# A state-space recurrence taken over chunks of four tokens instead of over single tokens

**Profiler page.** The page is one execution under the profiler, slowest core; times in us unless marked ns, Lnnn a source line. Parts: engine busy times, 40 slices in busy tenths (PEclk is TensorE's granted clock), DMA queues, the critical chain, the costliest instruction groups (busy, mean ns, idle before and its releaser), DMA issues.

```text
span 1237.5 us, 20184 instructions
## 1 busy us (share of the span) xinstructions
PE 1155.0 (93%) x7906; PEld 1047.6 (85%) x7906; DVE 801.6 (65%) x1109; ACT 562.0 (45%) x757; POOL 258.6 (21%) x195
## 2 busy tenths in 40 slices
PE   6999998889989999989859999999899689999997
PEld 6999998785689999989858999999776369999996
DVE  4766667655468988666744766666767645766665
ACT  6544345444565445565464544344311146434433
POOL 0500000230039999000100100000288800000000
PEclk9999998996999999999889999999898899999999
DMA  8645544340045555443322655545221203544540
GB/s 298 258 171 202 177 179 153 105 168 34 1 166 193 205 194 196 179 168 120 124 99 102 224 188 199 188 169 203 103 68 69 95 8 141 217 184 172 203 166 38
DMA packets 34460, 189.56 MB, mean 153 GB/s; under 512 B 3824, under 2 KB 4592, under 8 KB 18032
## 3 DMA queue, kind: packets, MB, share of 16 engines
q1 hardware_dynamic: 31968, 181.42, 40.0%
q10 hardware_dynamic: 2160, 6.50, 1.5%
q0 software_dynamic: 288, 1.05, 0.2%
HBM read 187.90 MB, written 1.05 MB: 153 GB/s over the span
## 4 chain that ended last, share of the span: by engine, by line
PE 79%; POOL 7%; DVE 5%; ACT 5%; issue 3%; DMA 1%; ACTq 0%; SPq 0%; DVEq 0%; POOLq 0%
PE ps L458 40%; PE ps L471 19%; PE ps L508 8%; PE ps L525 5%; POOL scratch L1703 4%; PE ps L543 2%; PE ps L567 2%; POOL chw L1690 1%; POOL chw L1692 1%; ACT gu_high L756 1%; DVE gu_low L1124 1%; PE ps L556 1%; DMA gu_raw<-in_wgu 1%; ACT hT_high L793 1%; PE ps L420 1%
## 5 line engine op out<-in xcount | busy, mean ns | idle before, releaser
L458 PE MATMUL ps<-hT_high,gu_high 128*128 128x256 f32 x1408 | 399.4, 284 | 5.2 <-DVE hT_low L1158 5.2
L458 PE MATMUL ps<-hT_low,gu_high 128*128 128x256 f32 x1408 | 399.1, 283 | 0.0
L458 PE MATMUL ps<-hT_high,gu_low 128*128 128x256 f32 x1408 | 399.1, 283 | 0.0
L458 PEld LDWEIGHTS ps<-hT_high,gu_high 128*128 128x128 f32 x1408 | 270.6, 192 | 9.7 <-issue 4.0
L458 PEld LDWEIGHTS ps<-hT_low,gu_high 128*128 128x128 f32 x1408 | 270.6, 192 | 3.1
L458 PEld LDWEIGHTS ps<-hT_high,gu_low 128*128 128x128 f32 x1408 | 270.7, 192 | 0.0
L818 ACT ACTIVATE gu_high<-gu_raw 128x2048 fp32r<-128x2048 f32 x86 | 164.7, 1915 | 127.4 <-PE ps L458 127.3
L1209 DVE TENSOR_TENSOR gu_low<-gu_raw,gu_high 128x2048 fp32r<-128x2048 f32 x86 | 199.9, 2324 | 20.2 <-ACT gu_high L818 20.1
L756 ACT ACTIVATE gu_high<-gu_raw 128x2048 fp32r<-128x2048 f32 x40 | 76.7, 1916 | 170.8 <-PE ps L508 131.3
L1193 DVE TENSOR_TENSOR ffn_s<-scratch,ps 128x256 f32<-128x256 f32 x88 | 36.8, 418 | 164.2 <-PE ps L458 164.2
L1124 DVE TENSOR_TENSOR gu_low<-gu_raw,gu_high 128x2048 fp32r<-128x2048 f32 x40 | 94.7, 2368 | 74.5 <-ACT gu_high L756 74.4
(11 more groups left out here) (214 smaller groups left out, 1925.7 us busy)
## 6 DMA issues: line engine op xcount, KB each, us to landing
gu_raw<-in_wgu SPq DMA_DIRECT2D x126, 1024.0 KB, 4.8
dn_raw<-in_wdn SPq DMA_DIRECT2D x88, 512.0 KB, 5.2
x<-in_x SPq DMA_DIRECT2D x2, 512.0 KB, 5.1
gu_raw<-in_wgu SPq DMA_DIRECT2D x2, 512.0 KB, 6.8
scratch<-in_glu ACTq DMA_DIRECT2D x1, 1024.0 KB, 6.9
chw<-in_biasM ACTq DMA_DIRECT2D x1, 1024.0 KB, 4.8
out_x<-scratch SPq DMA_DIRECT2D x4, 256.0 KB, 2.4
s5in<-in_s5in ACTq DMA_DIRECT2D x1, 768.0 KB, 6.9
```

Of the source, the lines that this page charges most:

```text
L458: i = nc.tensor.matmul(bank(4 + 2 * w + h)[:, 0:SEQ], gu[pw_][:, sl, o:o + P], hT[px][:, k, :], start=(pw_, px, k) == (0, 0, 0), stop=(pw_ ...
```

**Starting point.**

| | before |
|---|---|
| median of 3 runs | 1234.69 us (1232.1 to 1239.67) |
| the profiled execution, its own time | 1239.51 us |
| its span in the profile | 1237.5 us |
| busy TensorE (PE), VectorE (DVE), ScalarE (ACT), GpSimd (POOL) | 1155.0, 801.6, 562.0, 258.6 us |
| chain that ended last | PE 79%, POOL 7%, DVE 5%, ACT 5% |
| stretch 884 to 992 us: busy PE, DVE, ACT, POOL | 90.88, 74.62, 16.35, 85.74 us of 108 us |
| granted TensorE clock there and in the 22 us before it | 0.91, 1.00 |

**Computes.**

```python
def s5_branch(u, lam_re, lam_im, log_dt, b_re, b_im, c_re, c_im, d_skip, glu_w, glu_b):
    ...
    bu_re = jnp.einsum('bsgp,gnp->bsgn', uf, bb_re)
    bu_im = jnp.einsum('bsgp,gnp->bsgn', uf, bb_im)
    a_re = jnp.broadcast_to(ab_re, (1, S_) + ab_re.shape)
    a_im = jnp.broadcast_to(ab_im, (1, S_) + ab_im.shape)

    def combine(l, r):
        ar_l, ai_l, br_l, bi_l = l
        ar_r, ai_r, br_r, bi_r = r
        return (ar_r * ar_l - ai_r * ai_l,
                ar_r * ai_l + ai_r * ar_l,
                ar_r * br_l - ai_r * bi_l + br_r,
                ar_r * bi_l + ai_r * br_l + bi_r)

    _, _, x_re, x_im = lax.associative_scan(combine, (a_re, a_im, bu_re, bu_im), axis=1)
    y = (jnp.einsum('bsgn,gpn->bsgp', x_re, c_re.astype(f32))
         - jnp.einsum('bsgn,gpn->bsgp', x_im, c_im.astype(f32)))
    y = y.reshape(B_, S_, S5_WIDTH) + d_skip.astype(f32) * u.astype(f32)
    y = jax.nn.gelu(y)
    y = y * jax.nn.sigmoid(y @ glu_w.astype(f32) + glu_b.astype(f32))
    return y.astype(u.dtype)
...
def cd_mixer(h, w_in, lam_re, ...):
    proj = h @ w_in
    u, q, k, v = jnp.split(proj, [S5_WIDTH, S5_WIDTH + MOBA_WIDTH, S5_WIDTH + 2 * MOBA_WIDTH], axis=-1)
    y_s5 = s5_branch(u, ...)
    ...
    y_mb = moba_attention(heads(q), heads(k), heads(v))
    return jnp.concatenate([y_s5, y_mb], axis=-1) @ w_out
```

**Change tried.** The tokens of u are written in four blocks of 64: block b holds the tokens 4s + b. The state is kept only at the ends of 64 chunks of four tokens. The input to a chunk's state is summed on TensorE from four weights B, each multiplied by a power of the decay (`bb(k, part)`, 128 matmuls of 64 columns). The modulation, the two scans and the turning back then run over 64 chunks x 4 tiles x 4 blocks in single instructions of 1024 elements; a row of decays with zeros at the starts (`mag_row`) restarts the scan. The output of each token is summed from what the chunk's earlier state gives (`cc(part, h)`, C times a power, 128 matmuls of 63 columns) and from what the tokens of the chunk give to each other (`lag`, 64 small weights, built on the fly from B and C by 8 transposes and 64 matmuls, then 64 matmuls of 256 to 64 columns). GpSimd makes the powers, the four B and the four C well ahead, and has two sums of 1024 elements left in the stage, the last of them being the sum of the demodulation. The tables of angles shrink from 16 x 256 to 1024 columns. The order on TensorE becomes: projection 0, transposes, projection 1, lag weights, projection 2, inputs of the states, projections 3 to 7, output.

```diff
@@ -45,6 +45,8 @@
 N_NORM = 7
 S5_TILES = 16
 TWO_PI = 2 * math.pi
+S5_T = 4
+S5_C = SEQ // S5_T
 C1 = 6.28125
 C2 = 0.0019350051879882812
 C3 = TWO_PI - C1 - C2
...
@@ -156,8 +157,20 @@
             return scratch[:, at[0] - n:at[0]]
 
         postw = scratch[:, 0:2 * D].rearrange("p (t n) -> p t n", t=TT)
-        tabS = scratch[:, TABLES:TABLES + S5_TILES * SEQ].rearrange("p (j t) -> p j t", t=SEQ)
-        tabC = scratch[:, TABLES + S5_TILES * SEQ:].rearrange("p (j t) -> p j t", t=SEQ)
+        wide = scratch[:, TABLES:TABLES + 2 * S5_TILES * SEQ]
+        tabS, tabC = (wide[:, 1024 * k:1024 * (k + 1)].rearrange("p (q c) -> p q c", q=4) for k in range(2))
+
+        def bb(k, part):
+            n = 2 * k + part
+            block = wide[:, 2048 + 512 * n:2560 + 512 * n] if n < 6 else bb_tail[:, n - 6, :]
+            return block.rearrange("p (c m) -> p c m", c=4)
+
+        def cc(part, h):
+            block = (s5in[:, 0:1024] if (part, h) == (1, 1)
+                     else wide[:, 5120 + 1024 * (2 * part + h):6144 + 1024 * (2 * part + h)])
+            return block.rearrange("p (j k m) -> p j k m", j=8, k=S5_T)
+
+        lag = s5in[:, 1024:1536].rearrange("p (c l m) -> p c l m", c=4, l=S5_T)
 
         rB = scratch[:, TABLES - 2304:TABLES - 2048]
         squares = scratch[:, 5632:5632 + 2048].rearrange("p (k n) -> p k n", k=4)
...
@@ -666,43 +687,61 @@
             transposes(5)
             project(2, 0, 5, True)
             broadcast_rinv(4, 7)
+            pe.wait_ge(s["bb_ready"], 4 * S5_T)
+            for part in range(2):
+                for c in range(4):
+                    i = nc.tensor.transpose(bank(4 + part)[:, c * P:(c + 1) * P], bb(0, part)[:, c, :], ident[:, :])
+            i.then_inc(s["bT_psum"], 1)
             project(2, 1, 5, True)
+            pe.wait_ge(s["cc_ready"], 1)
+            pe.wait_ge(s["bT_ready"], 1)
+            for c in range(4):
+                for first in (True, False):
+                    for part in range(2):
+                        for q in range(4):
+                            j = 4 * c + q
+                            rhs = (c_raw[:, part, j, :] if first
+                                   else cc(part, j // 8)[:, j % 8, 0:S5_T - 1, :].rearrange("p k m -> p (k m)"))
+                            a0 = c * P + (0 if first else 32)
+                            i = nc.tensor.matmul(bank(6)[32 * q:32 * q + 32, a0:a0 + (32 if first else 96)],
+                                                 b_state[:, part, c, 32 * q:32 * q + 32], rhs,
+                                                 start=part == 0, stop=part == 1)
+            i.then_inc(s["lag_psum"], 1)
+            project(2, 2, 5, True)
             wait_unit(pe, 2, 1)
-            pe.wait_ge(s["bb_ready"], 4)
-
-            def s5_in(j):
-
-                c, q = j // 4, j % 4
-                if j >= 2:
-                    pe.wait_ge(s["s5_mod"], 2 * (j - 1))
-                r0 = slice(32 * q, 32 * q + 32)
+            pe.wait_ge(s["lag_ready"], 1)
+            pe.wait_ge(s["rB_ready"], 5)
+            for c in range(4):
                 for part in range(2):
-                    i = nc.tensor.matmul(bank(4 + j % 2)[:, part * SEQ:(part + 1) * SEQ],
-                                         bb[r0, part, c, :, :].rearrange("p g n -> p (g n)"),
-                                         uT[r0, c, :], start=True, stop=True)
-                i.then_inc(s["bu_done"], 1)
-
-            def s5_out(j):
-
-                c, q = j // 4, j % 4
-                pe.wait_ge(s["s5_dem"], 2 * (j + 1))
-                out = bank(6, 2)[32 * q:32 * q + 32, c * SEQ:(c + 1) * SEQ]
-                r = j % 2
-                terms = [(0, dC[:, r, 0, :]), (2, dS[:, r, 1, :]), (1, dS[:, r, 0, :]), (1, dC[:, r, 1, :])]
-                for k, (w, z) in enumerate(terms):
-                    i = nc.tensor.matmul(out, cc[:, w, j, :], z, start=k == 0, stop=k == 3)
+                    for b in range(S5_T):
+                        for q in range(4):
+                            r0 = slice(32 * q, 32 * q + 32)
+                            i = nc.tensor.matmul(
+                                bank(4 + q)[:, part * SEQ + c * S5_C:part * SEQ + (c + 1) * S5_C],
+                                bb(S5_T - 1 - b, part)[r0, c, :], uT[r0, c, b * S5_C:(b + 1) * S5_C],
+                                start=b == 0, stop=b == S5_T - 1)
+            i.then_inc(s["bu_done"], 1)
+            for v in range(3, 8):
+                project(2, v, 5, v < 6)
+            pe.wait_ge(s["s5_mod"], 4)
+            for c in range(4):
+                out = bank(6 + c // 2)[:, c % 2 * SEQ:(c % 2 + 1) * SEQ]
+                for l in range(S5_T):
+                    for q in range(4):
+                        r0 = slice(32 * q, 32 * q + 32)
+                        nc.tensor.matmul(out[r0, l * S5_C:SEQ], lag[r0, c, l, :], uT[r0, c, 0:SEQ - l * S5_C],
+                                         start=l == 0, stop=False)
+                if c == 0:
+                    pe.wait_ge(s["s5_dem"], 2)
+                for b in range(S5_T):
+                    for part, X in ((0, s5P4), (1, s5P1)):
+                        for q in range(4):
+                            j = 4 * c + q
+                            i = nc.tensor.matmul(
+                                out[32 * q:32 * q + 32, b * S5_C + 1:(b + 1) * S5_C],
+                                cc(part, j // 8)[:, j % 8, b, :], X[:, q, c * S5_C:(c + 1) * S5_C - 1],
+                                start=False, stop=(b, part) == (S5_T - 1, 1))
                 i.then_inc(s["y_done"], 1)
-
-            pe.wait_ge(s["cc_ready"], 1)
-            s5_in(0)
-            s5_in(1)
-            for j in range(S5_TILES):
-                if j + 2 < S5_TILES:
-                    s5_in(j + 2)
-                if j % 2 == 0 and j < 12:
-                    v = 2 + j // 2
-                    project(2, v, 5, v // 2 != 3)
-                s5_out(j)
             wait_unit(pe, 2, 7)
             for o in range(4):
                 for k in range(4):
...
@@ -1084,7 +1126,15 @@
                     gu_high(MIX_ITEM[2] + v + 2)
                 else:
                     evacuate(2, v, vM[:, :, (v % 2) * SEQ:(v % 2 + 1) * SEQ])
-            act.wait_ge(s["s5_scan"], 2 * S5_TILES)
+                if v == 0:
+                    act.wait_ge(s["cc_ready"], 1)
+                    act.wait_ge(s["bT_psum"], 1)
+                    nc.scalar.activation(chw[:, 4:8, :], bank(4, 2), ACT.Copy).then_inc(s["bT_ready"], 1)
+                if v == 1:
+                    act.wait_ge(s["lag_psum"], 1)
+                    nc.scalar.activation(lag.rearrange("p c l m -> p (c l m)"), bank(6), ACT.Copy) \
+                      .then_inc(s["lag_ready"], 1)
+            act.wait_ge(s["s5_dem"], 2)
             act.dma_start(biasM, a["biasM"]).then_inc(s["biasM_loaded"], 16)
...
@@ -1491,42 +1542,53 @@
             norm_rows(5)
 
 
-            dve.wait_ge(s["trig"], 8)
-
-            def both(tab, j):
-                return tab[:, j, :].unsqueeze(1).broadcast_to([P, 2, SEQ])
-
-            def s5_modulate(j):
-                dve.wait_ge(s["bu_done"], j + 1)
-                if j >= 2:
-                    dve.wait_ge(s["s5_scan"], 2 * (j - 1))
-                bu = bank(4 + j % 2).rearrange("p (h s) -> p h s", h=2)
-                nc.vector.tensor_tensor(pc[:, j % 2, :, :], bu, both(tabC, j), ALU.mult) \
-                  .then_inc(s["s5_mod"], 1)
-                nc.vector.tensor_tensor(pw[:, j % 2, :, :], bu, both(tabS, j), ALU.mult) \
-                  .then_inc(s["s5_mod"], 1)
-
             row_scale(4, 7)
             for v in range(2):
-                evacuate(2, v, uT[:, 2 * v:2 * v + 2, :])
-            s5_modulate(0)
-            for j in range(S5_TILES):
-                if j + 1 < S5_TILES:
-                    s5_modulate(j + 1)
-                dve.wait_ge(s["zin_ready"], 2 * (j + 1))
-                if j >= 2:
-                    dve.wait_ge(s["s5_dem"], 2 * (j - 1))
+                dve.wait_ge(s["proj_done"], UNITS[2] + v + 1)
                 for h in range(2):
-                    nc.vector.tensor_tensor_scan(zz[:, j % 2, h, :],
-                                                 s5s["mag"][:, j:j + 1].broadcast_to([P, SEQ]),
-                                                 pc[:, j % 2, h, :], 0.0, ALU.mult, ALU.add) \
-                      .then_inc(s["s5_scan"], 1)
-                v = j // 2 + 1
-                if j % 2 == 0 and 2 <= v < 6:
-                    evacuate(2, v, (qM, kM)[v // 2 - 1][:, 2 * (v % 2):2 * (v % 2) + 2, :])
-                elif j % 2 == 0 and 6 <= v < 8:
-                    gu_low(MIX_ITEM[2] + v + 2)
-            dve.wait_ge(s["y_done"], S5_TILES)
+                    i = nc.vector.tensor_tensor(in_time(uT[:, 2 * v + h, :]),
+                                                bank(v % 4)[:, h * SEQ:(h + 1) * SEQ].rearrange("p (s b) -> p s b", b=S5_T),
```

(229 more changed lines are left out.)

**Predicted.** GpSimd was taken to pace the 107 us stage. Transposes 1, lag weights 8, projections 34.6, state inputs 13, tail 5 and output 24 made 86 us, 21 less: 1213 us, range 1197 to 1234.

**After the run.** Faster: a run takes 3.8% less time than it did.

The kernel with the change takes 1186.37 us (median of 4 runs, 1184.87 to 1191.62) where the kernel before took 1233.39 us in the same runs (1231.9 to 1239.67): a ratio of 0.9617, 95% interval 0.9572 to 0.9662, 47 us less. The forecast was 1213 us, at most 1234 and at least 1197 us.

The account below looks back on a forecast made before the run.

Parts of the forecast that it names:

- GpSimd sets the pace.: Stage from projection 1's end to the last output sum, 107 us: GpSimd's products and sums, about 88 us over 16 tiles, bound it.
- The new matmuls overlap partly.: New small matmuls on TensorE, four positions in turn: taken to overlap partly, 46 us in all; their sizes were the open point.
- Lag weights: Term of the stage's sum: building the lag weights was put at about 8 us.
- state inputs: Term of the stage's sum: the matmuls for the state inputs were put at about 13 us.
- the output at 24: Term of the stage's sum: the output after projection 7 and the tail was put at about 24 us.
- The sign had been in the trace: Small matmuls before: two 32-row tiles side by side took 1.14 us, one 32-column tile 1.91, each 8 records; so neighbours overlap.
- A tail of 5 us behind projection 7.: Stage's end: VectorE's and GpSimd's work still running after projection 7 was put at about 5 us before the output.
- VectorE's chain hides behind projections 3 to 7: After the state inputs: VectorE's chain and GpSimd's last sum, 33 us with weight splits, mostly hidden by projections 3 to 7.
- The six projections: Term of the stage's sum: six projections on TensorE at 5.76 us each, 34.6 us.
- The 768 records might not overlap and cost 80 us, 1248 us.: Rival for 384 new matmuls: 0.1 us a record, 80 us not 46, stage 13 us later; slower by over 1%: 0.07.
- the transposes: Term of the stage's sum: transposes counted from 884.3 us on at 1 us.

**Why the prediction was wrong.**

The direction was right, but the forecast gain was less than half of what came: about 21 us forecast, 47 measured. Some 20 of the 47 us come from the element work that left GpSimd and VectorE. The larger rest, the main cause of the measured outcome, is that TensorE's own small matmuls in the recurrence fell from 46.4 us (their cost at full clock) to 20.7 us, because the new ones run on the array's four 32-wide positions side by side. They are not fewer: 384 in place of 96, on 30592 columns of moving operand in all in place of 24576. With the same 384 matmuls in another order, one position at a time, the kernel took 1227.3 us beside 1238.6 us for the kernel before: a ratio of 0.9925 instead of 0.9617, and the stage, from the end of projection 1 to the end of the output, took 98.4 us instead of 57.9. There the granted clock fell as well; at full clock these matmuls would have come to about 45 us, an estimate from the records of that run, nearly the cost of the old ones.

- **"GpSimd sets the pace."** This step was half right. GpSimd was busy for 85.74 of the stage's 108 us and stood on the chain of waits, but TensorE was busy for 90.88 us there and waited for GpSimd only 11.9 us. With GpSimd's work cut to a quarter the kernel gained 16 us, 12.3 of them in the stage, and TensorE was then busy for 64.00 of 64 us while projections stood between the tiles. With VectorE's cut as well the kernel gained 20.8 us and the stage took 87.3 us, near TensorE's floor of 81.0. Of the 19.7 us that the stage lost by that, 11.0 are waits of TensorE (16.3 us before, 5.3 then) and 8.6 are the same work done at a higher granted clock (90.6 us busy at 0.90, 82.0 at 0.98). So the element work was worth some 20 us and no more. The prediction did not size the old small matmuls at all; at 1.85 us for a tile's output and 1.05 for its input they were 46.4 us, as much as it gave to the new ones. Leaving the small matmuls at their old cost leads to just the 20 us or so that were forecast.
- **"The new matmuls overlap partly."** This is the step that failed, as three terms of the sum. Lag weights were put at 8 us and took 1.96; state inputs at 13 and took 7.30; the output at 24 and took 11.5, of which 2.1 us were pauses in issue. Together 24 us too much. The sign had been in the trace, and was read too low: two tiles of 32 rows side by side took 1.14 us for 8 records, which the prediction held against 1.91 us for another shape (a 32-column tile); one such tile of 32 rows alone takes 1.05 us for its 4 records, so the second came almost free. At the same granted clock of 1.00, 64 records of 63 columns took 1.02 us in turn over four positions and 3.07 us one position at a time. The Trainium skill, "TensorE: Matmul & The Clock Gate", Part 3 (packing small matmuls), says that matmuls in different 32-wide tiles of the array run concurrently, and gives 3.07 times for four row tiles of 512 columns. The traces agree that they do; the factor here is 3.0 for four column tiles of 63 columns, and about 2.2, an estimate, for four row tiles of 64 columns.
- **"A tail of 5 us behind projection 7."** There was none. Projection 7 ended at 925.52, its output matmuls began at once, and the first one that reads GpSimd's last sum began at 926.73, 0.6 us after that sum was done. That VectorE's chain hides behind projections 3 to 7 was right: from the end of the inputs to that sum it took 31.8 us (33 forecast, with the weight splits), and with the last sum on VectorE, 3 us shorter, the ratio was 0.965 beside 0.962, no difference. The six projections cost 37.1 us instead of 34.6; 1.9 us of that are waits for their weights' low parts while VectorE was in the chain (the chain of waits runs through VectorE's splits from 902 to 919 us).
- **"The 768 records might not overlap and cost 80 us, 1248 us."** Run in that way they cost about 59 us for lag weights, inputs and output together, part of it at the lower clock, and 1227 us. It is the right rival, and the order of the loops decides it.

The sum closes. The forecast's terms made 85.6 us; less 24.2 for the matmuls that overlapped, less the tail of 5, less 1 for the transposes (they run ahead of projection 1, outside the stage), and with 2.5 more for the projections, they are the 57.9 us measured. From the kernel before it is 107.0 us, less 19.7 us that end when the element work is small (87.3), less 25.7 us by which the small matmuls shrank, less 3.7 us of waits and small rests. By the estimate of 45 us for the new matmuls unpacked, nearly all of the 25.7 us comes from packing and not from the shorter matmuls. The old scheme with its own matmuls packed was not run, so what packing alone would have given there stays open.

**What to carry to other kernels.**

When the chain of waits names a slow engine, look at what the next engine's busy time in the same stretch is before pricing the removal: here TensorE was busy 91 of 108 us, and taking three quarters of GpSimd's work away alone was worth 16 us. Small matmuls are to be costed by position, not by count: 384 of them with the four positions innermost in the loop took 21 us, and 59 us with the position further out (about 45 at full clock, an estimate), the same instructions on the same data. When an algorithm is restructured, work out the time of each engine in the stage before and after, the fast engines too, and let the largest set each of the two: the gain is their difference.

**What the runs showed that was not expected.**

**The clock fell under a busy TensorE.** While the input matmuls (32 of 128 rows, 64 columns) ran one position at a time, TensorE was busy for 24.00 of 24.00 us, by records whose ends are modelled, and the granted clock was 0.50, the lower of its two levels, 1.2 GHz. With the four positions in turn the same matmuls ran at 1.00. In both kernels a projection at full clock, 2.4 GHz, had run just before. It did not fall under every matmul run in that way: the lag weights and the first 13 us of the output, one position at a time as well, ran at 1.00. The Trainium skill, "TensorE: Matmul & The Clock Gate", Part 1, lists the low level as that of an idle engine; here the records show no idle time, and the measurement decides.

**The same GpSimd sum took 2.40 and 4.30 us.** Both are 1024 elements from SBUF. The first ran beside VectorE products that read PSUM, the second (921.85 to 926.15) beside a weight split of VectorE with two SBUF inputs (921.63 to 923.91). The 1.9 us more are about the 2.06 us for which the split still ran. The Trainium skill, "SBUF — State Buffer", section "SBUF: two separate sides", says that VectorE with two SBUF inputs and GpSimd share a port that one of them holds for a whole instruction; the trace agrees.

**Pauses in issue.** The output of the state has two gaps of 1.25 and 0.81 us in which TensorE waited for nothing that the profile shows. With the last sum on VectorE they are there again, behind the same records (1.82 and 1.09 us); with one position at a time they are not. In both kernels a packet of the instruction queue moved 0.5 to 2 us ahead of each gap (near 930.6 and 934.0 us in the changed one), which would fit instructions that came late. That is not shown: what makes the gaps was not tried.
